# Expert products of a mixture-of-experts trunk: one fp32 product replaced by three fp32r products of split weights

**Trace summary.** The page is one execution under the profiler, slowest core; times in us unless marked ns, Lnnn a source line. Parts: engine busy times, 40 slices in busy tenths (PEclk is TensorE's granted clock), DMA queues, the critical chain, the costliest instruction groups (busy, mean ns, idle before and its releaser), DMA issues.

```text
span 1613.0 us, 14911 instructions
## 1 busy us (share of the span) xinstructions
PE 1412.6 (88%) x5208; PEld 892.4 (55%) x5209; DVE 509.0 (32%) x1211; ACT 300.7 (19%) x535; POOL 146.4 (9%) x163
## 2 busy tenths in 40 slices
PE   7898999499999999929888998999689999999940
PEld 5585588444444444418766776788544444444420
DVE  4234644501111111164353553525521111111124
ACT  3322231110101101032132222322110100111000
POOL 0000100201001100023000000000110110011014
PEclk9799999599999999968998598599789999999975
DMA  6121010677787778731203002010658877887722
GB/s 218 52 105 53 20 60 27 222 284 277 286 326 284 279 292 329 275 129 43 101 1 105 1 1 104 24 56 13 222 202 315 298 276 285 323 292 281 270 80 86
DMA packets 121625, 278.10 MB, mean 172 GB/s; under 512 B 11713, under 2 KB 11969, under 8 KB 121570
## 3 DMA queue, kind: packets, MB, share of 16 engines
q1 hardware_dynamic: 102752, 241.18, 41.4%
q0 software_dynamic: 15232, 35.81, 6.0%
q10 hardware_dynamic: 3586, 0.38, 0.2%
HBM read 273.08 MB, written 23.13 MB: 184 GB/s over the span
## 4 chain that ended last, share of the span: by engine, by line
PE 82%; DVE 9%; issue 3%; ACT 2%; POOL 2%; DMA 2%; ACTq 0%; DVEq 0%; POOLq 0%
PE ps L677 28%; PE ps L687 14%; PE ps L566 9%; PE ps L567 8%; PE ps L568 8%; PE ps L904 3%; PE ps L884 2%; PE ps L607 2%; DVE arena L1380 1%; PE ps L560 1%; PE ps L693 1%; PE ps L893 1%; DVE ring_r L1178 1%; PE ps L659 1%; POOL resid L445 1%
## 5 line engine op out<-in xcount | busy, mean ns | idle before, releaser
L677 PE MATMUL ps<-ring,arena 128*128 128x512 f32 x1024 | 451.0, 599 | 1.3 <-ACT arena L1028 1.3
L677 PEld LDWEIGHTS ps<-ring,arena 128*128 128x128 f32 x1024 | 193.5, 192 | 233.9 <-issue 231.8
L687 PE MATMUL ps<-ring,arena 128*128 128x512 f32 x512 | 228.3, 599 | 0.5
L1380 DVE SCALAR_TENSOR_TENSOR arena<-arena,tokg,ps 128x512 f32<-128x512 f32 x32 | 23.9, 748 | 416.5 <-PE ps L677 416.5
L687 PEld LDWEIGHTS ps<-ring,arena 128*128 128x128 f32 x512 | 94.6, 190 | 109.4 <-issue 99.5
L566 PE MATMUL ps<-ring_r,featT 128*128 128x512 f32 x384 | 152.8, 398 | 1.0 <-DVE arena L1540 0.5
L567 PE MATMUL ps<-ring_r,featT 128*128 128x512 f32 x384 | 150.6, 392 | 0.0
L568 PE MATMUL ps<-ring_r 128*128 128x512 f32 x384 | 150.6, 392 | 0.0
L1178 DVE TENSOR_TENSOR ring_r<-ring,ring_r 128x1024 fp32r<-128x1024 f32 x72 | 84.6, 1221 | 56.2 <-ACT ring_r L955 56.2
L462 POOL DMA_INDIRECT y_rows<-arena,tokv x32 | 32.7, 1020 | 668.8 <-DVE arena L1413 642.9
L1413 DVE COPY arena<-ps 128x512 f32<-128x512 f32 x32 | 22.1, 692 | 212.1 <-PE ps L687 212.1
(11 more groups left out here) (232 smaller groups left out, 1431.7 us busy)
## 6 DMA issues: line engine op xcount, KB each, us to landing
ring<-in_moe_w_gate_dram SPq DMA_DIRECT2D x32, 2048.0 KB, 11.1
ring<-in_moe_w_up_dram SPq DMA_DIRECT2D x32, 2048.0 KB, 15.9
ring<-in_moe_w_down_dram SPq DMA_DIRECT2D x32, 2048.0 KB, 20.4
ring<-in_gla_w_in_dram SPq DMA_DIRECT2D x6, 2048.0 KB, 8.1
ring<-in_kv_w_dram SPq DMA_DIRECT2D x4, 2048.0 KB, 8.9
arena<-y_rows POOLq DMA_DIRECT2D x8, 1024.0 KB, 6.2
ring<-in_fox_w_qg_dram SPq DMA_DIRECT2D x4, 2048.0 KB, 7.9
ring<-in_gla_w_out_dram SPq DMA_DIRECT2D x2, 2048.0 KB, 7.9
```

The lines of the kernel that those rows point to most:

```text
L677: mm = pe.matmul(ps[:, bank, :], xT[:, k * P:(k + 1) * P], w_of(n, K)[:, k, :], start=k == 0, stop=k == K - 1)
L687: mm = pe.matmul(ps[:, 4 + b, :], hidT[:, k * P:(k + 1) * P], w[:, k, b * BANK:(b + 1) * BANK], start=k == 0, stop=k == KE - 1)
L1380: return dve.scalar_tensor_tensor(out=hid, in0=silu, scalar=gate, in1=ps[:, 3, :], op0=ALU.mult, op1=ALU.mult)
```

**Timings so far.**

| what | value |
|---|---|
| median of 3 runs | 1616.92 us |
| the profiled execution | 1614.65 us |
| its span, first to last instruction | 1613.0 us |
| TensorE busy | 1412.6 us, 88% |
| VectorE busy | 509.0 us, 32% |
| ScalarE busy | 300.7 us, 19% |
| mean granted TensorE clock | 0.908 of 2.4 GHz |
| DMA traffic | 278.10 MB |

**Reference program.**

```python
def grouped_moe(x, router_w, router_bias, w_gate, w_up, w_down):
    # 16 experts in 4 groups; each token takes the best 2 experts of its best group
    ...
    h = silu(einsum('td,edf->tef', xt, w_gate)) * einsum('td,edf->tef', xt, w_up)
    h = h * gates[..., None]
    y = einsum('tef,efd->td', h, w_down)
```

**Modification.**

- Every expert product becomes the three fp32r matmuls of `products`. ScalarE rounds each half (1 MB, 128x2048) of each weight matrix to its high part (`high_half`), and VectorE subtracts it for the low part, which overwrites the original (`low_half`). The gathered rows and the hidden rows are split in the same way when they leave PSUM (`take_rows`, `hidT`).
- The loads are halves of 1 MB. Eight raw halves fit into four ring slots; six high halves fit into the other two slots and a part of the arena. A load waits until the half eight before it was used, a high part until the half six before it was used.
- The loop over experts is unrolled in full and software-pipelined: TensorE's order is gate(e), turn rows(e+1), up(e), down(e-1), turn hidden(e), table(e+3). Gathers go three ahead; ScalarE alone copies the result of the down product out.
- The first two halves are loaded and split in the tail of the mixer, the next two just before the first expert.
- The path for more than 128 rows stands behind the loop, under one test of the largest count for each layer, and loads its weights again.

```diff
+    HALF = K * BANK // 2
+    RAW_HALVES, HIGH_HALVES = 8, 6
+    RAW_SLOTS = [(1, 0, 2, 3), (0, 1, 2, 3)]
+    for e_ in range(E + 1):
+        if e_ < E:
+            turns += [("gate", e_), ("up", e_)]
+        if e_ >= 1:
+            turns.append(("down", e_ - 1))
...
+        def half_views(L, n):
+            slot, c = half_slot(L, n)
+            turn = (n % HIGH_HALVES) // 2
+            high = high_arena[:, n % 2, :] if turn == 0 else ring_r[:, (4, 5)[turn - 1], c]
+            return ring[:, slot, c], high, ring_r[:, slot, c]
...
-                sp.wait_ge(w_free, before_moe[L])
-                with sp.Fori(0, E // BODY) as i:
...
+                for n in range(HALVES):
+                    kind, e = turns[n // 2]
+                    if n < 2:
+                        sp.wait_ge(w_free, before_moe[L] - 2)
+                    elif n < RAW_HALVES:
+                        sp.wait_ge(w_free, before_moe[L])
+                    else:
+                        sp.wait_ge(half_used, half_count(L, n - RAW_HALVES))
...
+                    sp.dma_start(ring[:, slot, c].rearrange("p (k f) -> p k f", k=ks),
+                                 src[:, h * ks:(h + 1) * ks, :]).then_inc(half_loaded[n % RAW_HALVES], 16)
...
+                def wide(o, left, kind, e):
+                    for h in range(2):
+                        n = half_of(kind, e, h)
+                        pe.wait_ge(half_low, half_count(L, n))
+                        _, high, low = (v.rearrange("p (k f) -> p k f", k=K // 2) for v in half_views(L, n))
+                        for m in range(K // 2):
+                            k = h * (K // 2) + m
+                            rows = slice(k * P, (k + 1) * P)
+                            mm = products(o, (left[:, 0, rows], left[:, 1, rows]), (high[:, m, :], low[:, m, :]), k)
+                        mm.then_inc(half_used, 1)
...
+                for e in range(E + 1):
+                    if e < E:
+                        pe.wait_ge(xt_ev, 2 * (E * L + e + 1))
+                        wide(ps[:, 2, :], xgT[:, e % 2, :, :], "gate", e)
+                    if e + 1 < E:
+                        pe.wait_ge(gathered[(e + 1) % 2], 16 * (8 * L + (e + 1) // 2 + 1))
+                        turn_rows(xg[:, (e + 1) % 2, :], xt_done)
+                    if e < E:
+                        if e >= 1:
+                            pe.wait_ge(hid_done, E * L + e)
+                        wide(ps[:, 3, :], xgT[:, e % 2, :, :], "up", e)
+                    if e >= 1:
+                        pe.wait_ge(ht_ev, E * L + e)
+                        if e >= 2:
+                            pe.wait_ge(y_ev, 2 * (E * L + e - 1))
+                        down(e - 1)
+                    if e < E:
+                        pe.wait_ge(hid_done, E * L + e + 1)
+                        turn_hidden(hid).then_inc(ht_done, 1)
+                    if e + 3 < E:
+                        pe.wait_ge(hot, E * L + e + 4)
+                        pe.wait_ge(tbl_ev, 2 * (E * L + e + 3))
+                        table(e + 3, onehot[:, (e + 3) % 2, :]).then_inc(tbl_done, 1)
...
                 split(out_piece + 1)
+                high_half(L, 0)
+                high_half(L, 1)
...
+                high_half(L, 2)
+                high_half(L, 3)
+                take_rows(0)
+                for e in range(E + 1):
+                    if e >= 1:
+                        high_half(L, half_of("down", e - 1, 0))
+                        high_half(L, half_of("down", e - 1, 1))
+                    if e + 1 < E:
+                        take_rows(e + 1)
+                    if e < E:
+                        act.wait_ge(half_used, half_count(L, half_of("gate", e, 1)))
...
+                        act.activation(silu, ps[:, 2, :], ACT.Silu).then_inc(silu_done, 1)
+                    if e + 1 < E:
+                        for kind in ("gate", "up"):
+                            high_half(L, half_of(kind, e + 1, 0))
+                            high_half(L, half_of(kind, e + 1, 1))
+                    if e >= 1:
+                        act.wait_ge(half_used, half_count(L, half_of("down", e - 1, 1)))
...
+                        for b in range(2):
+                            act.copy(yb[:, (e - 1) % 2, b * BANK:(b + 1) * BANK], ps[:, 4 + b, :]).then_inc(y_ev, 1)
+                    if e < E:
+                        act.wait_ge(ht_done, E * L + e + 1)
+                        act.copy(hidT[:, 0, :], ps[:, 6, :]).then_inc(ht_high, 1)
...
+                    if 1 <= s <= 2:
+                        low_half(L, s - 1)
...
+                low_half(L, 2)
+                low_half(L, 3)
+                take_rows(0)
+                for e in range(E + 1):
+                    if e >= 1:
+                        low_half(L, half_of("down", e - 1, 0))
+                    if e + 3 < E:
+                        dve.wait_ge(tbl_done, E * L + e + 2)
+                        one_hots4(dve, e + 3, onehot[:, (e + 3) % 2, :], hot, ranks, slot1)
+                    if e >= 1:
+                        low_half(L, half_of("down", e - 1, 1))
+                    if e + 1 < E:
+                        take_rows(e + 1)
+                        low_half(L, half_of("gate", e + 1, 0))
+                        low_half(L, half_of("gate", e + 1, 1))
+                    if e < E:
...
+                        dve.scalar_tensor_tensor(out=hid, in0=silu, scalar=tokg[:, e % TABLES:e % TABLES + 1],
+                                                 in1=ps[:, 3, :], op0=ALU.mult, op1=ALU.mult).then_inc(hid_done, 1)
+                    if e + 1 < E:
+                        low_half(L, half_of("up", e + 1, 0))
+                        low_half(L, half_of("up", e + 1, 1))
+                    if e < E:
+                        dve.wait_ge(ht_high, E * L + e + 1)
+                        dve.tensor_tensor(hidT[:, 1, :], ps[:, 6, :], hidT[:, 0, :].bitcast(F32),
+                                          ALU.subtract).then_inc(ht_ev, 1)
...
```

More of the change, by code:

```diff
@@ L483, in experts @@
                 pool.wait_ge(counted, L + 1)
-                with pool.Fori(0, E // BODY) as i:
-                    for j in range(BODY):
-                        e = i * BODY + j
+                most = pool.value_load(counts[0:1, E:E + 1], min_val=0, max_val=S)
+                with pool.If(most > P):
+                    with pool.Fori(0, E) as e:
                         n = pool.value_load(counts[0:1, bass.ds(e, 1)], min_val=0, max_val=S)
-                        pool.wait_ge(tbl_ev, (e + TB + 3) * 2)
-                        pool.wait_ge(xt_done, (e + XT + 1) * 2)
-                        gather(xg[:, j % 2, :], tokv[:, (j + 2) % 4, 0:1], gathered[j % 2])
-                        pool.wait_ge(y_act, e + EX + 1)
-                        pool.wait_ge(y_dve, e + EX + 1)
-                        scatter(yb[:, j % 2, :], tokv[:, j % 4, 1:2], scattered[j % 2])
@@ new lines, in down @@
+                def down(e):
+                    for h in range(2):
+                        n = half_of("down", e, h)
+                        pe.wait_ge(half_low, half_count(L, n))
+                        _, high, low = (v.rearrange("p (k f) -> p k f", k=KE // 2) for v in half_views(L, n))
+                        for m in range(KE // 2):
+                            k = h * (KE // 2) + m
+                            rows = slice(k * P, (k + 1) * P)
+                            for b in range(2):
+                                c = slice(b * BANK, (b + 1) * BANK)
+                                mm = products(ps[:, 4 + b, :], (hidT[:, 0, rows], hidT[:, 1, rows]),
+                                              (high[:, m, c], low[:, m, c]), k, KE)
+                        mm.then_inc(half_used, 1)
@@ L1030, in experts @@
[L1030 to L1045 removed]
+                        act.wait_ge(xt_done, 2 * (E * L + e) + kk + 1)
@@ L1061, in experts @@
                         act.nop()
+                    act.nop()
+                with act.Else():
+                    act.nop()
+                act.sem_inc(cold_end, 1)
             for t in range(T):
@@ L1377, in take_table, with take_rows @@
                     dve.tensor_reduce(gate, ps[:, 7, 2:4], AX.X, ALU.add).then_inc(done, 1)
-                def hidden(gate):
-                    return dve.scalar_tensor_tensor(out=hid, in0=silu, scalar=gate, in1=ps[:, 3, :],
-                                                    op0=ALU.mult, op1=ALU.mult)
+                def take_rows(e):
+                    for kk in range(2):
+                        c = slice(kk * BANK, (kk + 1) * BANK)
+                        dve.wait_ge(xt_high, 2 * (E * L + e) + kk + 1)
+                        dve.tensor_tensor(xgT[:, e % 2, 1, c], ps[:, kk, :], xgT[:, e % 2, 0, c].bitcast(F32),
+                                          ALU.subtract).then_inc(xt_ev, 1)
                 for e in range(2):
@@ L1444, in experts @@
                         dve.nop()
+                    dve.nop()
```

(3 more changed lines are left out.)

322 lines of the change are left out of this document (161 added, 161 removed).

**Predicted.** The expert stage was taken as bound by TensorE cycles, before and after. Expert 0 18.9, experts 1 to 14 254.2 and expert 15 24.4 make 297.5 against 372.2 us; with +1.7 and +0.7, -72.3 a layer: 1472 us, range 1456 to 1512.

**Outcome.** Run time went down by 8.1%.

The changed kernel takes 1487.0 us (median of 10 runs, 1484.6 to 1503.9) against 1616.9 us for the kernel before beside it: ratio 0.919 (0.914 to 0.924). The profiled execution took 1485.66 us with a span of 1484.0. So where a few microseconds matter I compare the expert stages inside the profiled executions, and not medians.

What follows compares the result with a forecast made beforehand.

Steps and rivals of the forecast that it cites:

- TensorE-bound case: Expert stage: TensorE stays the bound, 1460 to 1484 us in all; chance 0.60.
- DMA case: Expert stage: DMA becomes the bound at 18.7 to 20.4 us an expert, 1487 to 1537 us in all; chance 0.20.
- 0.2%: Whole kernel: a measurement can tell a difference of 0.2%, about 3 us, from no change.
- TensorE, steady: Steady expert: 24 products as three matmuls plus transposes and table take 18.22 us, 4.9 less than 23.14.
- Splitting: Weight halves: 2.2 us each on VectorE, 1.9 on ScalarE; 16.9 and 14.7 us an expert, hidden below TensorE's 18.22.
- DMA: Expert loads: 6.80 MB at 380 GB/s need 17.9 us an expert, hidden behind TensorE, so 0 added.
- 2% to spare: Expert loads: margin claimed between the 17.9 us of DMA and the 18.22 us of an expert.
- rival at 18.7 us and above: Expert loads: DMA as the bound, 18.7 to 20.4 us an expert, +15 to +65 us; chance 0.20.
- Start of the stage: Before expert 0's gate product: two low halves ahead of the rows delay it by 1.7 us.
- Expert 0: First expert of a layer: TensorE waits 4 us for the hidden product; 18.9 us with transposes and table.
- Expert 15: Last expert of a layer: a wait of 2.1 us, then the last down product of 5.5; 24.4 us.
- fetch rival: Unrolled expert program: instructions fetched late, 8.4 us once an expert, 1741 us in all; chance 0.03.

Runs made afterwards that it cites:

- end edit: Changed kernel with the last down product's halves, down(15), rounded and subtracted ahead of the results of down(14): 1492.4 us.
- all three together: Changed kernel with the end edit, the start edit and rows first combined, run twice: 1478.7 us, then 1469.5 us.
- start edit: Changed kernel with the first halves of gate(1) rounded and subtracted ahead of expert 0's rows: 1491.4 us.
- rows first: Changed kernel with VectorE taking expert 0's rows ahead of its two low halves of up(0): 1500.0 us.

**Why the prediction was right, and where it was off.**

The forecast was 1472 in 1456 to 1512, faster; measured 1487. By the time alone one would take this for a rival: 1487.0 lies above the 1460 to 1484 of the TensorE-bound case and on the edge of the DMA case (1487 to 1537). The period, the windows and the runs with half the loads say otherwise. The sentence that a measurement can tell 0.2% was too hopeful as well, with groups 18.5 us apart. By the steps of the prediction:

*TensorE, steady: right.* 18.22 us predicted, 18.13 measured, TensorE busy throughout at full clock, and starts 0.23 us apart. The distances between starts in the mixers carried over without loss, though VectorE and ScalarE are far busier here.

*Splitting: right.* Low halves 2.2 predicted, 2.29 measured; high halves 1.9 and 1.92. VectorE at 16.9 us an expert in the sum, 16.6 when it is itself the bound. The hidden product was ready 2.6 us ahead of its use, as laid out: at 397.73 against 400.32. VectorE's 93% holds for the steady part, not for the stage.

*DMA: right in its effect, too hopeful in its margin.* I took 17.9 us an expert from the 380 GB/s of a 16 us stretch; with the other engines' work cut the floor is 18.3. The "2% to spare" did not exist: that the term came out at nothing is in part luck, since TensorE and the DMA queues stand level; a kernel with a shorter TensorE part would have stopped there, as the one with two matmuls did. The rival at 18.7 us and above did not occur. Nor did the rule of the Trainium skill, "DMA: Bandwidth & Descriptors", section "Specifications", which would put an expert at an estimated 19.0 us: the windows show 372 GB/s over 240 us, and 377 in the experiment with one matmul. The same page of the Trainium skill, in its section "Measured (HBM→SBUF, 128 partitions, SWDGE, issued from GpSimd)", gives that figure for two neighbouring cores that stream at once; this kernel runs on one core.

*Start of the stage: right.* +1.7 predicted; the distance from turning to gate grew by 1.83 us (2.62 to 4.45).

*Expert 0: the mechanism right, its size short.* The wait was put at 4 us and is 4.13. What I left out is that the clock was low again behind the wait: the matmuls from 345.3 to 348.4 run at half of it. And the first gate product, slow from 325.1 to 331.3, takes 8.5 us (325.13 to 333.60) instead of my 7.5. Instead of 18.9, expert 0 takes 20.15 (325.13 to 345.28), and 1.6 more is lost behind it: +2.8 us a layer. These slow stretches differ from one execution to the next: in layer 0 of the kernel with the end edit, whose start is that of the changed kernel, the one at the start of the gate product lasts 2.7 us and the one behind the wait 4.

*Expert 15: the step that failed.* I put a wait of 2.1 us ahead of the last down product, from result copies, cast and low part, with the weights ready. Measured: 5.43. The weights were not ready, because ScalarE's program has the halves of down(e) behind the results of down(e-1), which in the steady state gate and up cover, and at the end nothing does. I laid one period out and put the end together from its parts without asking what stands behind the copies in ScalarE's queue. Then the slow clock follows, and the last down product takes some 8.5 us where I had 5.5. That is +3.3 and +3.0, 6.3 us a layer. The end edit takes out 3.49 of waiting and 2.86 behind it, so both parts are shown, and what remains is 1.94: the wait that I had priced at 2.1. The low clock's share varies: in ten stages with the wait of 5.43 us, from the start of the last down product to the last scatter 9.0 to 10.5 us pass.

The sum of these: +2.8 (expert 0), +6.3 (expert 15), -1.3 (14 steady experts at 0.09 less), some 8 us a layer and 16 in both, against 1487.0 - 1472.0 = 15 in the times. The steady part has nothing to do with it.

*The fetch rival: absent.* q8 has 48 packets, 0.79 MB (34 and 0.56 before), and TensorE is busy for 240.00 of 240 us.

**What to carry to other kernels.**

When a loop is software-pipelined, write out its first and last trip engine by engine, in program order, and not from the steady period: what gate and up hide in the middle is bare at both ends, and here two reorderings gave back some 12 us a layer at the ends. A wait of TensorE of the length seen here (4.1 and 5.4 us) costs itself and, for the slow clock behind it, a quarter to a half again (1.6 us behind the first, 1.4 to 2.9 behind the second). And before a second resource is called "hidden with a few per cent to spare", measure it alone: take the work of the others away until it sets the period.

**What the runs showed of the hardware that I hadn't expected.**

*The clock after a wait.* Every wait of 4.13 us in these profiles is followed by matmuls 0.43 us apart for 2 to 4 us, and every wait of 5.43 us with three matmuls by such for 3 to 6. Behind the 1.94 us of the end edit the matmuls are at full speed from the second on; so they are in five of the six stages that have this wait, but not in the sixth, layer 1 of all three together, the second time:

```profile
1409.37 0.80 PE L612 MATMUL ps<-ring_r,hidT_r 128*128 128x512 f32 x1 [1.94 <-DVE hidT_r L1538]
1409.96 0.63 PE L613 MATMUL ps<-ring_r,hidT_r 128*128 128x512 f32 x1
1410.39 0.63 PE L614 MATMUL ps<-ring_r,hidT_r 128*128 128x512 f32 x1
```

There the slow part lasts 3 us and costs 1.6. So the rival of the end edit (the clock falls in a gap of 2 us too) holds now and then. In the kernel with two matmuls and light loads, which waits in every expert (2.06 to 3.66 us in four in a row), the gate product starts at full speed and then falls to 1.2 GHz (starts 0.43 us apart from 443.1 to 446.1) in one expert, and in the next, behind 2.08, it doesn't. What tells these apart stays open.

*The two groups of times.* Layer 1's attention has four head groups with the same code in all kernels here. Windows of 10 us in the first and the second of them, in the changed kernel and then in the one with the end edit:

```profile
760.00:770.00 10.00, 9.49 (x64) 7.62 (x64) 9.15 (x34) 3.94 (x13) 0.00 (x0) 1.00 0.00 0
820.00:830.00 10.00, 9.30 (x35) 7.06 (x33) 6.89 (x19) 2.92 (x8) 0.00 (x0) 0.50 0.00 0
```

```profile
760.00:770.00 10.00, 10.00 (x37) 7.86 (x36) 5.37 (x19) 2.38 (x8) 0.00 (x0) 0.50 0.00 0
820.00:830.00 10.00, 7.84 (x26) 5.61 (x27) 7.11 (x21) 4.45 (x12) 0.00 (x0) 0.50 0.29 110
```

The granted clock is 0.50 in some groups and 1.00 in others. In the profiles of before, of the changed kernel and of the one with one matmul two of the four are slow; in those of the end edit, the start edit, rows first, all three and two matmuls it is three. One more slow group costs 18.5 us, which is the distance between the groups of times. What decides it isn't settled: the code there is the same, and only its start differs by some microseconds (the first head group starts at 755.0 in the changed kernel and at 749.0 with the end edit). The upper group of times holds 5 of 6, 3 of 4 and 4 of 4 runs of the single edits, 7 of 12 of all three together, 5 of 16 of the changed kernel and 8 of 49 of the kernel before; whether the edits cause that or chance does, stays open, and it is the reason why the medians of the single edits hide what they save.
